# Scores of the differential attention from stacked high and low parts

## The chip, the cores and the metric

One core of one Trainium2 chip runs the whole program. The metric is device time in microseconds (us); it is given as the median of several runs. TensorE multiplies, VectorE, ScalarE and GpSimd work on tiles, and the SP queue (SyncE) issues most DMAs. Stationary weights are loaded into TensorE by instructions of their own, which overlap its products.

## What is computed

Two blocks of a transformer, one after the other, for 512 tokens and width 1024: a dilated attention, a differential attention, then an mLSTM with a recurrent branch, a sliding-window attention, two cross attentions and two feed-forward layers. The change touches the differential attention alone, 8 heads with two maps of 64 dimensions each:

```python
q = rope(q, pos).reshape(B, S, DIFF_HEADS, 2, DIFF_QK_DIM)   # S = 512, 8 heads, 2 maps, 64
k = rope(k, pos).reshape(B, S, DIFF_HEADS, 2, DIFF_QK_DIM)
s = jnp.einsum('bqhcd,bkhcd->bchqk', qblk, k) * scale        # qblk: a block of 128 queries
s = jnp.where(kpos[None, :] <= qpos[:, None], s, -jnp.inf)
p = jax.nn.softmax(s, axis=-1)
a = p[:, 0] - lam * p[:, 1]
o = jnp.einsum('bhqk,bkhd->bqhd', a, v)                      # then normalised, gated, projected
```

## The kernel before

**Projections.** All large products are made from two parts. A weight tile (128 x 1024 in float32, 512 KB, loaded in halves of 256 KB by the SP queue into one of two raw places) is copied by ScalarE to its high part (`wh`, in the format fp32r, which TensorE reads at one pass), and GpSimd subtracts that from the tile to give the low part (`wl`, `rest`, L563). TensorE then makes three products per 128 rows: high by high, high by low, low by high (`three`, L604), 24 products of 512 columns for a tile. Four tiles of the ring (`G_RING`) lie ready: the split of tile n + 3 is made while TensorE works on tile n. SP loads tile n + 5 once GpSimd is done with tile n + 3.

**Stages of the differential attention.** Stage L (0 to 7) works on four tiles: the queries, keys, values and gate of head L (j = 0 to 3). Beside it stands the attention of head A = L - 1, in four units u = 0 to 3 of 128 queries, each against (u + 1) * 128 keys, and the rest of head A - 1. Stages 1 and 2 are written out, 3 to 6 are a loop of two stages made twice, 7 is written out; `diff_last` is the end of heads 6 and 7 beside the start of the output projection. TensorE's order in a stage is: a tile of j, then values of unit j - 2, transposes of unit j - 1, scores of unit j. The scores of a unit are two products in plain float32, one for each map, over 64 rows each (`diff_scores`, L898, made by L661). Their banks are taken by VectorE, which adds the mask and takes the maximum (L2127), ScalarE makes the exponentials (L1478) and then copies the transposed weights (L1484), VectorE combines the maps' weights (`diff_weights`, L2325, its last operation is L2335), and TensorE transposes them (L668), for which it waits on VectorE. So a unit goes round all engines between its scores and the transposes one tile later.

**Rotation.** ScalarE takes the tile of queries or keys out of PSUM (L1497), SP swaps halves of 32 rows with four DMAs (`swap_halves`, L504), and VectorE makes three operations (`turn`: cosine L2158, sine L2162, difference L2164). The rotated queries and keys of a head have places of two heads (`fq(p)`, `fk(p)`). VectorE's order in `diff_stage` (L2347) is: values in, result of head A - 2, weights of unit 3 of head A - 1, gate, maximum and weights of unit 0, rotation of the queries, maximum and weights of unit 1, the norm of head A - 1 (L2288, L1980 to L1992) with the maximum of unit 2 inside, weights of unit 2, scaling of head A - 1 (L2308), and the rotation of the keys with the maximum of unit 3 inside it.

**Queues.** Each engine executes in its own order, so a wait holds all that stands behind it. ScalarE's order in a stage at j is: exponentials of unit j - 1, split of tile n + 3, taking tile j from PSUM, copying of transposed unit j - 1. GpSimd has nothing but the `rest` of each tile, two operations. SP has the loads, and behind loads 0 and 1 of a stage the swaps.

## Time and profile before

| | |
|---|---|
| time, median of 3 runs | 2352.15 us (2350.76 to 2353.95) |
| span of the profiled execution | 2348.8 us |
| TensorE products busy | 2307.0 us, 98% |
| weight loads busy | 1906.9 us, 81% |
| VectorE busy | 1454.6 us, 62% |
| ScalarE busy | 1213.6 us, 52% |
| GpSimd busy | 1201.3 us, 51% |
| SP queue | 28.1% of the 16 DMA engines' time |

The profiled execution is one run; the span is measured from its first to its last instruction. TensorE's products overlap each other, so their durations do not add up: what a product costs is the distance from start to start. The differential attention's stages lie between 634 us (stage 0) and 857 us, some 30 us each; its end goes on to about 893 us. "Stage 5" below is the stretch from about 793 to 823 us.

### The profile page before, as it was taken

The page shows a single profiled execution, that of the slowest core. Times are in us where ns is not written, and L with a number is a line of the kernel's source. Part 1 is how long each engine was busy: PE and PEld are TensorE (multiplying, and loading weights), DVE is VectorE, ACT ScalarE, POOL GpSimd, SP SyncE. Part 2 cuts the span into 40 slices and gives each one's busy share as a digit, 9 for nine tenths or more (in the row PEclk, how much of TensorE's full clock was granted, in tenths as well). Part 3 has the DMA queues.
Part 4 walks back from the last instruction along what each step waited for, and adds up shares of the span by engine and source line. Part 5 has one row for each costly group of instructions (what it writes and reads, how often), then busy time and mean ns, then how long its engine had stood idle before and what let it go on. Part 6 is the DMA issues. An engine that isn't in the chain of part 4 may idle for free.

```text
span 2348.8 us, 38915 instructions
## 1 busy us (share of the span) xinstructions
PE 2307.0 (98%) x13186; PEld 1906.9 (81%) x13186; DVE 1454.6 (62%) x2444; ACT 1213.6 (52%) x2606; POOL 1201.3 (51%) x834
## 2 busy tenths in 40 slices
PE   8999999999999999999999999999999999999998
PEld 7888787787877778778898988888766988988886
DVE  6555556545567776673454566787685514657686
ACT  5343334344655555654644754554576734645453
POOL 4444344442443334533662478786422742587885
PEclk9999999999999999999999999999999999999999
DMA  5333233331332222222431223232223431232231
GB/s 195 119 95 102 94 104 102 101 97 62 135 108 90 85 68 81 85 72 78 165 123 62 92 81 130 86 112 95 90 69 104 140 103 55 90 117 99 99 108 72
DMA packets 126555, 232.84 MB, mean 99 GB/s; under 512 B 17200, under 2 KB 17456, under 8 KB 126384
## 3 DMA queue, kind: packets, MB, share of 16 engines
q1 hardware_dynamic: 123536, 220.08, 28.1%
q10 hardware_dynamic: 2848, 10.49, 1.3%
q8 instruction: 106, 1.74, 0.3%
q14 instruction: 65, 0.53, 0.1%
HBM read 208.48 MB, written 2.10 MB: 90 GB/s over the span
## 4 chain that ended last, share of the span: by engine, by line
PE 63%; issue 18%; POOL 10%; DVE 5%; ACT 2%; DVEq 1%; ACTq 1%; POOLq 0%; DMA 0%
PE PS L604 55%; POOL wl L563 8%; PE PS L661 3%; PE PS L673 3%; POOL w L563 2%; PE PS L668 1%; PE PS L628 1%; DVE H L2094 1%; DVEq L1975 1%; DVE work L2127 0%; DVE ul L2084 0%; ACT work L1357 0%; DVEq L2128 0%; DVE work L2008 0%; ACT wh L1333 0%
## 5 line engine op out<-in xcount | busy, mean ns | idle before, releaser
L563 POOL TENSOR_TENSOR wl<-raw,wh 128x512 fp32r<-128x512 f32 x502 | 718.7, 1456 | 853.6 <-ACT wh L1333 458.0
L604 PE MATMUL PS<-uh,wh 128*128 128x512 f32 (+1 forms) x2088 | 763.3, 366 | 2.5 <-DVE ul L2027 0.9
L604 PE MATMUL PS<-uh,wl 128*128 128x512 f32 (+1 forms) x2088 | 747.2, 358 | 0.0
L604 PE MATMUL PS<-ul,wh 128*128 128x512 f32 (+1 forms) x2088 | 746.4, 357 | 0.0
L604 PEld LDWEIGHTS PS<-uh,wh 128*128 128x128 f32 x2088 | 395.7, 189 | 80.4 <-issue 14.8
L604 PEld LDWEIGHTS PS<-uh,wl 128*128 128x128 f32 x2088 | 395.4, 189 | 58.8
L604 PEld LDWEIGHTS PS<-ul,wh 128*128 128x128 f32 x2088 | 396.0, 190 | 53.5 <-issue 0.5
L563 POOL TENSOR_TENSOR wl<-diagonals,wh 128x512 fp32r<-128x512 f32 x212 | 295.8, 1420 | 181.0 <-ACT wh L1333 141.0
L1497 ACT ACTIVATE work<-PS 128x512 f32<-128x512 f32 (+1 forms) x152 | 87.4, 575 | 334.2 <-PE PS L604 256.4
L604 PE MATMUL PS<-wh,forms 128*128 128x512 f32 x784 | 241.4, 389 | 0.0
L1333 ACT ACTIVATE wh<-raw 128x512 fp32r<-128x512 f32 x312 | 178.7, 622 | 95.6 <-PE PS L604 86.0
L604 PE MATMUL PS<-wh,uh 128*128 128x512 f32 x448 | 179.7, 401 | 2.8 <-DVE ul L2084 2.7
L604 PE MATMUL PS<-wl,uh 128*128 128x512 f32 x448 | 175.2, 391 | 0.0
L604 PE MATMUL PS<-wh,ul 128*128 128x512 f32 x448 | 175.0, 391 | 0.0
L1333 ACT ACTIVATE wh<-diagonals 128x512 fp32r<-128x512 f32 x212 | 122.1, 623 | 99.6 <-PE PS L604 94.1
L604 PEld LDWEIGHTS PS<-wh,forms 128*128 128x128 f32 x784 | 147.1, 188 | 30.5
L2730 DVE TENSOR_TENSOR work<-work,PS 128x1024 f32<-128x1024 f32 x84 | 102.5, 1220 | 103.2 <-PE PS L604 102.0
L604 PE MATMUL PS<-wl,forms 128*128 128x512 f32 x392 | 152.5, 389 | 0.0
L1478 ACT ACTIVATE work<-work,stat 128x512 f32<-128x512 f32 (+3 forms) x160 | 97.4, 609 | 94.2 <-DVEq L2128 93.0
L661 PE MATMUL PS<-work 64*32 64x128 f32 (+8 forms) x1568 | 134.5, 351 | 3.7 <-DVEq L2128 2.9
L1318 ACT ACTIVATE wh<-raw 128x512 fp32r<-128x512 f32 x190 | 109.6, 624 | 14.3 <-issue 11.3
L604 PEld LDWEIGHTS PS<-wh,uh 128*128 128x128 f32 x448 | 84.5, 189 | 25.7 <-issue 9.5
(267 smaller groups left out, 3447.8 us busy)
## 6 DMA issues: line engine op xcount, KB each, us to landing
raw<-tiles_dram SPq DMA_DIRECT2D x534, 256.0 KB, 2.6
diagonals<-tiles_dram SPq DMA_DIRECT2D x212, 256.0 KB, 2.9
work<-work SPq DMA_DIRECT2D x296, 64.0 KB, 2.0
gB<-post_dram ACTq DMA_DIRECT2D x8, 512.0 KB, 3.8
H<-x_dram SPq DMA_DIRECT2D x4, 512.0 KB, 5.4
H<-x_dram ACTq DMA_DIRECT2D x4, 512.0 KB, 4.6
work<-mem_dram ACTq DMA_DIRECT2D x2, 1024.0 KB, 7.1
out_dram<-H ACTq DMA_DIRECT2D x4, 512.0 KB, 2.7
```

The lines of the kernel that those rows point to most:

```text
L563: nc.gpsimd.tensor_tensor(w_of(wl, slot)[:, hc], src[:, hc], w_of(wh, slot)[:, hc].bitcast(F32), ALU.subtract).then_inc(lo_ready, 1)
L604: last = nc.tensor.matmul(out, a, b, start=start and m == 0, stop=stop and m == 2, skip_group_check=goes_on)
L628: last = nc.tensor.transpose(half_ps(half, k, banks)[:, t * P:(t + 1) * P], xn[:, 2 * half + t, k * P:(k + 1) * P], ident)
L661: ins = nc.tensor.matmul(o, q, k, start=first, stop=last)
L668: last = nc.tensor.transpose(ps[:, n * P:(n + 1) * P], a, ident)
L673: last = nc.tensor.matmul(out, a, b, start=n == 0, stop=n == len(pairs) - 1)
L1318: nc.scalar.activation(w_of(wh, slot)[:, hc], raw[:, raw_slot, hc], ACT.Copy).then_inc(hi_ready, 1)
L1333: nc.scalar.activation(w_of(wh, slot)[:, hc], src[:, hc], ACT.Copy).then_inc(hi_ready, 1)
L1478: last = nc.scalar.activation(sm, sm, ACT.Exp, bias=bias, scale=-1.0, accum_out=d)
L1497: nc.scalar.activation(dst, PS[:, bank, 0:width], ACT.Copy).then_inc(lin_evac, 1)
L1975: v.drain()
L2730: v.tensor_tensor(sums[i], sums[i], region, ALU.add).then_inc(y_evac, 1)
```

## The change

High and low parts are also made of the rotated queries and keys. For each head ScalarE copies the rotated queries and, later, the rotated keys to their high parts (`high_part`), GpSimd subtracts to give the low parts (`low_part`, ahead of the `rest` of two of the four tiles), and SP makes four DMAs for each: `stack_queries` puts the high part of a map's 64 rows on one half of the 128 rows and the low part on the other, `stack_keys` puts both parts of a map's keys on both halves. A unit's scores are then four products over 128 rows in fp32r, two for each map: stack by high keys, and stack by low keys. Both wait for the stacks at unit 0. The rotated parts have one place each; the stacks have places of two heads, in the fifth slot of the weight ring and in `work`. SP waits for the parts ahead of the loads of j = 2 and j = 3. VectorE's rotation of the keys moves from the end of the stage to between the maximum and the weights of unit 1, all at one time, and the maximum of unit 3 stands alone at the end.

```diff
@@ -111,12 +111,16 @@
         colv = sb("colv", [P, NCOLS])
         rgw_sb = sb("rgw_sb", [P, 8, P])
         gB = sb("gB", [P, D])
+        with nc.sbuf_tensor("key_parts", [P, 2, S], F32R) as key_parts:
+            pass
         maskd = sb("maskd", [P, TT * 512], BF16)
         maskn = sb("maskn", [P, 768])
         stat = sb("stat", [P, 368])
 
 
         with nc.sbuf_tensor("work", [P, 16384], F32) as work:
+            pass
+        with nc.sbuf_tensor("work_parts", [P, 16384], F32R) as work_parts:
             pass
         forms = sb("forms", [P, 16, S], F32R)
         sb("work_rest", [P, 8192])
@@ -186,6 +190,10 @@
         hid_ready = sem("hid_ready")
         h_tile = sem("h_tile")
         head_done = sem("head_done")
+        parts_hi = sem("parts_hi")
+        parts_lo = sem("parts_lo")
+        queries_stacked = sem("queries_stacked")
+        keys_stacked = sem("keys_stacked")
         act_step = sem("act_step")
         dve_step = sem("dve_step")
         pe_step = sem("pe_step")
@@ -305,8 +313,10 @@
         dpt = H[:, :, :].rearrange("p n (h c) -> p n h c", h=2)
 
         def fraw(a): return wk(512 * (a % 2))
-        def fq(p): return wk(1024 + 512 * p)
-        def fk(p): return wk(2048 + 512 * p)
+        fq, fk = wk(1024), wk(1536)
+        query_parts = work_parts[:, 2048:3072].rearrange("p (c n) -> p c n", c=2)
+        def query_stack(p, m): return w5[:, p, 512 * m:512 * m + 512]
+        def key_stack(p): return work_parts[:, 11264 + 2048 * p:13312 + 2048 * p].rearrange("p (m c n) -> p m c n", m=2, c=2)
         def fv(p): return wk(3072 + 512 * p).rearrange("p (t n) -> p t n", t=TT)
         fvt = wk(4096)
         def fgate(p): return wk(4608 + 512 * p)
@@ -512,12 +522,36 @@
                         swap_halves(draw(j), j, i * 10 + (j + 1))
             for n in range(N_D + 5, BASE["diff"] + 5):
                 load(n, n % 2)
-            with sp.Fori(0, HP) as i:
-                for j in range(4):
-                    n = i * 4 + (BASE["diff"] + j + 5)
-                    load(n, (BASE["diff"] + j + 5) % 2)
-                    if j < 2:
-                        swap_halves(fraw(j), j, i * 4 + (LIN["diff"] + j + 1))
+            def stack_queries(p, parts):
+
+                sp.wait_ge(parts_lo, parts)
+                for m in range(2):
+                    for c in range(2):
+                        to = 64 * (m ^ c)
+                        sp.dma_start(query_stack(p, m)[to:to + 64, :].bitcast(F32),
+                                     query_parts[64 * m:64 * m + 64, c, :].bitcast(F32))\
+                            .then_inc(queries_stacked, 16)
+
+            def stack_keys(p, parts):
+
+                sp.wait_ge(parts_lo, parts)
+                for m in range(2):
+                    for to in (0, 64):
+                        sp.dma_start(key_stack(p)[to:to + 64, m, :, :].bitcast(F32),
+                                     key_parts[64 * m:64 * m + 64, :, :].bitcast(F32))\
+                            .then_inc(keys_stacked, 16)
+
+            with sp.Fori(0, HP // 2) as i:
+                for p in range(2):
+                    for j in range(4):
+                        n = i * 8 + (BASE["diff"] + 4 * p + j + 5)
+                        if j == 2:
+                            stack_queries(p, i * 4 + (2 * p + 1))
+                        if j == 3:
+                            stack_keys(p, i * 4 + (2 * p + 2))
+                        load(n, (BASE["diff"] + j + 5) % 2)
+                        if j < 2:
+                            swap_halves(fraw(j), j, i * 8 + (LIN["diff"] + 4 * p + j + 1))
             def loads(first, end):
 
                 back = first - load_of(first)
@@ -582,7 +616,21 @@
                     rest(n, slot_of(n), form_source(n)[0])
 
             in_units = BASE["sw"] + 9
-            rests(N_D, BASE["x0"])
+            def low_part(parts, src, n):
+
+                pool.wait_ge(parts_hi, n)
+                nc.gpsimd.tensor_tensor(parts[:, 1, :], src, parts[:, 0, :].bitcast(F32), ALU.subtract).then_inc(parts_lo, 1)
+
+            d = BASE["diff"]
+            rests(N_D, d + 3)
+            with pool.Fori(0, HP) as i:
+                for j in range(4):
+                    if j == 2:
+                        low_part(query_parts, fq, i * 2 + 1)
+                    if j == 3:
+                        low_part(key_parts, fk, i * 2 + 2)
+                    rest(i * 4 + (d + 3 + j), slot_of(d + 3 + j), raw_of_tile(d + 3 + j))
+            rests(d + 3 + 4 * HP, BASE["x0"])
             rests(BASE["x0"], BASE["ff0"])
             ff_rests(0)
             rests(BASE["sw"], in_units)
@@ -897,9 +945,12 @@
 
             def diff_scores(A, p, u):
                 w = (u + 1) * P
+                if u == 0:
+                    pe.wait_ge(queries_stacked, A * 64 + 64)
+                    pe.wait_ge(keys_stacked, A * 64 + 64)
                 scores(A * 4 + (UNIT["diff"] + u),
-                       [(PS[:, SB0 + m, 0:w], fq(p)[64 * m:64 * m + 64, u * P:w], fk(p)[64 * m:64 * m + 64, 0:w], True, True)
-                        for m in range(2)])
+                       [(PS[:, SB0 + m, 0:w], query_stack(p, m)[:, u * P:w], key_stack(p)[:, m, c, 0:w],
+                         c == 0, c == 1) for m in range(2) for c in range(2)])
 
             def diff_stage(L, A, par):
 
@@ -1598,6 +1649,11 @@
             def diff_pt(A, u):
                 pt(A * 4 + (UNIT["diff"] + u), fpt(u)[:, 0:(u + 1) * P], PS[:, TB0, 0:(u + 1) * P])
 
+            def high_part(parts, src, turned):
+
+                act.wait_ge(aux_taken, turned)
+                nc.scalar.activation(parts[:, 0, :], src, ACT.Copy).then_inc(parts_hi, 1)
+
             def diff_stage(L, A, par):
                 ap = 1 - par
                 former = A is not None and not (isinstance(A, int) and A == 0)
@@ -1608,6 +1664,8 @@
                         diff_exps(A - 1, par, 3)
                     n = L * 4 + (BASE["diff"] + j)
                     first = isinstance(L, int) and L == 0
+                    if j == 2:
+                        high_part(query_parts, fq, L * 3 + (AUX["diff"] + 1))
                     if not (first and j == 0):
                         split(n + 3, (slot_of(BASE["diff"]) + j + 3) % G_RING, (j + 3) % 2,
                               L * 2 + (BASE["diff"] // 2 + (j + 3) // 2 + 1), G_RING)
@@ -1627,6 +1685,8 @@
                         diff_pt(A - 1, 3)
                     if A is not None and j >= 1:
                         diff_pt(A, j - 1)
+                    if j == 2:
+                        high_part(key_parts, fk, L * 3 + (AUX["diff"] + 2))
                     if former and j == 1:
                         diff_squares(A - 1, par)
 
@@ -2336,8 +2396,8 @@
                                        ALU.mult, ALU.add)
                 v.drain().then_inc(probs_ready, 1)
 
-            def diff_rotate(L, a, par, between=None):
-                turn((fk if a else fq)(par), fraw(a), a, L * 4 + (LIN["diff"] + a + 1), L + 25, ftmp, between=between)
+            def diff_rotate(L, a):
+                turn(fk if a else fq, fraw(a), a, L * 4 + (LIN["diff"] + a + 1), L + 25, ftmp)
 
             def diff_values_in(A, p):
 
@@ -2356,9 +2416,11 @@
                     silu(fgate(ap), fgraw, fgexp, A * 4 + (LIN["diff"] + 4))
                     diff_max(A, 0)
                     diff_weights(A, ap, 0)
-                diff_rotate(L, 0, par)
+                diff_rotate(L, 0)
                 if A is not None:
                     diff_max(A, 1)
+                diff_rotate(L, 1)
+                if A is not None:
                     diff_weights(A, ap, 1)
                     if former:
                         diff_norm(A - 1, par, between=lambda: diff_max(A, 2))
@@ -2367,7 +2429,7 @@
                     diff_weights(A, ap, 2)
                     if former:
                         diff_scaled(A - 1, par)
-                diff_rotate(L, 1, par, between=None if A is None else lambda: last_max(L, A))
+                    last_max(L, A)
 
             def last_max(L, A):
```

## Rows read from the trace of the kernel before

**Rows 1.** page, its head: span of the profiled execution

```profile
span 2348.8 us, 38915 instructions
```

**Rows 2.** table of stretches, a stretch of one stage's length; busy us (instructions) per engine, granted clock, DMA share, GB/s

```profile
802.00:832.00 30.00, 30.00 (x153) 23.56 (x151) 22.25 (x58) 15.95 (x43) 11.04 (x8) 1.00 0.27 88
```

**Rows 3.** chain that ended last, in order of time, stage 5: start us, us, what

```profile
814.09 0.85 PE PS L661 x4
...
814.93 5.68 PE PS L604 x24
...
821.38 1.06 PE PS L661 x4
```

**Rows 4.** the same chain in stage 0, products of 256 columns

```profile
634.20 11.77 PE PS L604 x96
```

**Rows 5.** list by time, TensorE, stage 5: start us, us, engine, line, operation, tiles

```profile
813.70 0.38 PE L668 MATMUL PS<-cst,work 128*128 128x128 f32 x2
...
820.89 0.49 PE L668 MATMUL PS<-cst,work 128*128 128x128 f32 x3
```

**Rows 6.** list by time, VectorE, stage 5; in brackets idle before, and releaser

```profile
806.83 0.69 DVE L2164 TENSOR_TENSOR work<-work 128x512 f32<-128x512 f32 x1
...
811.02 0.16 DVE L2329 RECIPROCAL stat<-stat 128x1 f32<-128x1 f32 x1 [1.97 <-ACTq L1479]
...
811.62 0.49 DVE L2335 SCALAR_TENSOR_TENSOR work<-work,stat 128x256 f32<-128x256 f32 x1
...
812.23 1.05 DVE L2288 TENSOR_SCALAR stat<-stat 128x4 f32<-128x4 f32 x1
...
813.36 1.15 DVE L1980 TENSOR_SCALAR stat<-stat 128x4 int32<-128x4 int32 x1
...
814.99 0.55 DVE L2127 CUSTOM_DVE_ANT_0 work<-PS,maskn 128x384 f32<-128x384 f32 x1 [0.16 <-issue]
...
818.95 1.05 DVE L2335 SCALAR_TENSOR_TENSOR work<-work,stat 128x384 f32<-128x384 f32 x1
```

**Rows 7.** list by time, ScalarE, stage 5

```profile
811.12 1.16 ACT L1318 ACTIVATE wh<-raw 128x512 fp32r<-128x512 f32 x2 [0.15 <-issue]
...
816.09 0.62 ACT L1478 ACTIVATE work<-work,stat 128x384 f32<-128x384 f32 x1 [1.51 <-DVEq L2128]
```

**Rows 8.** list by time, GpSimd, stage 5

```profile
811.83 2.66 POOL L563 TENSOR_TENSOR wl<-raw,wh 128x512 fp32r<-128x512 f32 x2 [5.62 <-ACT wh L1318]
```

**Rows 9.** list by time, SP queue, stage 5: swap of the keys' halves

```profile
806.99 2.41 SPq L504 DMA_DIRECT2D work<-work  x4
```

**Rows 10.** list by time, SP queue, stage 0: swaps of queries and keys

```profile
638.05 2.42 SPq L504 DMA_DIRECT2D work<-work  x4
...
641.80 3.11 SPq L504 DMA_DIRECT2D work<-work  x4
```

**Rows 11.** list by time, VectorE, stage 0: first use of the swapped queries

```profile
641.91 1.44 DVE L2162 TENSOR_TENSOR work<-work,cst 128x512 f32<-128x512 f32 x1 [3.16 <-DMA work<-work]
```

**Rows 12.** list by time, VectorE, stage 7: a product of 4 numbers

```profile
848.40 1.10 DVE L1992 SCALAR_TENSOR_TENSOR stat<-stat 128x4 f32<-128x4 f32 x1
```

**Rows 13.** list by time, GpSimd, stage 7

```profile
848.17 2.55 POOL L563 TENSOR_TENSOR wl<-raw,wh 128x512 fp32r<-128x512 f32 x2 [3.91 <-ACT wh L1318]
```

**Rows 14.** page, DMA issues: KB each, median us to landing

```profile
raw<-tiles_dram SPq DMA_DIRECT2D x534, 256.0 KB, 2.6
```

**Rows 15.** list by time, ScalarE, stage 1: split

```profile
661.29 1.16 ACT L1318 ACTIVATE wh<-raw 128x512 fp32r<-128x512 f32 x2 [0.15 <-issue]
```

**Rows 16.** list by time, SP queue, stage 1: swap of the keys' halves

```profile
658.69 2.42 SPq L504 DMA_DIRECT2D work<-work  x4
```

**Rows 17.** list by time, TensorE, stage 1: first scores, transposes of unit 1

```profile
651.81 0.49 PE L661 MATMUL PS<-work 64*128 64x128 f32 x4
...
664.46 0.38 PE L668 MATMUL PS<-cst,work 128*128 128x128 f32 x2
```

**Rows 18.** list by time, TensorE, end of the phase: first scores of head 7

```profile
858.31 0.49 PE L661 MATMUL PS<-work 64*128 64x128 f32 x4 [0.43 <-DVE work L2345]
```

## The prediction

> **What bounds the kernel now.** I read the page first for the span of the profiled execution [rows 1], then the table of stretches [rows 2]: in a stretch of one stage of the differential attention, TensorE is busy for all 30.00 us, VectorE for 22.25, ScalarE for 15.95 and GpSimd for 11.04, at a granted clock of 1.00, that is 2.4 GHz. So a stage of 30 us is bound by TensorE's own instructions, and the change can act in two ways only: it changes how long TensorE works, or it makes TensorE wait for something that is ready in time today. The chain that ended last, taken in order of time [rows 3, 4], gives TensorE's pitches. The lists of instructions by engine [rows 5 to 10] give what stands before its two tightest waits, and [rows 11 to 18] single places, the beginning and the end of the phase.
>
> **Scores on TensorE.** Today a unit is two products (4 instructions, each product taking two). Those of 512 keys take 1.06 us and those of 384 take 0.85 [rows 3]: 0.21 less for 128 columns. By that step 256 keys take 0.64 and 128 take 0.43, 2.98 us a head. After the change there are four products over 128 rows in the projections' format. A projection product of 512 columns has a pitch of 5.68/24 = 0.237 us [rows 3], one of 256 columns 11.77/96 = 0.123 [rows 4]. Between them 384 columns are 0.180 (middle). For 128 columns no row exists: above, the 0.123 of 256 columns; below, 0.066, the slope of the two pitches carried on. I take 0.11, near the upper row, as a weight load of the same size is needed. Four times each: 0.95 + 0.72 + 0.49 + 0.44 = 2.60. That saves 0.38 us a head, 3.0 us for eight; with the lower bound of the 128 columns 4.4 us, and nothing at all if a product of 512 columns came out at 1.06/4 = 0.265 and the others alike.
>
> Why so little: the number of instructions stays the same. Today's unit of 512 keys is four instructions of 1.06/4 = 0.265 us, afterwards it is four of 0.237. The Trainium skill says (FP8 and Floating Point Precision, TensorE Precision Notes) that true FP32 takes four passes, eight for the two maps; at a pass of 0.237 that would be 1.90 us, and the change would save 0.95. The row's 1.06 goes against that count taken alone, and agrees with what the skill says beside it (TensorEngine Tiling (Array Packing), Overview), that products with a contraction of at most 64 can run side by side, up to twice as fast.
>
> **The new path of the keys, in the steady stage.** VectorE's order is changed: it rotates the keys right after the maximum of unit 1 and before the weights of unit 1. ScalarE copies the high parts, GpSimd subtracts, the SP queue copies. All of it is put in front of, or in between, work that TensorE waits for:
> - Keys' halves are swapped from 806.99 on [rows 9]. In stage 0 such a swap, issued at 638.05, was usable at 641.91 [rows 10, 11], 3.86 us later, so here at 810.85. Two operations of 0.69 [rows 6] follow: 810.85 to 812.3. Today VectorE is idle in this place for 1.97 us and begins the weights at 811.02 [rows 6]; now it begins them at 812.4, 1.4 later.
> - ScalarE's copy of the queries (1.16/2 = 0.6) takes the place of the split at 811.12 [rows 7], so GpSimd's subtraction of the queries is ready where that of the weights starts now, at 811.83 [rows 8]. One GpSimd operation is 2.66/2 = 1.3.
> - These two engines shut each other out. A product of 4 numbers, elsewhere 0.16, took 1.10 us where GpSimd had started its pair 0.2 us before [rows 12, 13]; two scalar operations on 4 numbers took 1.05 and 1.15 at 812.23 and 813.36, each ending with one of GpSimd's two operations [rows 6, 8]. The rule of the Trainium skill, SBUF — State Buffer, Who interferes with whom, is an exclusive lock for the whole instruction, taken by whoever issues first; by that rule the terms here would be the same, and it adds that an operation of VectorE with at most one input in SBUF, outside its two-port modes, stays free of it.
> - So: GpSimd's queries run 812.3 to 813.6; the weights' last operation, due 0.6 behind their first [rows 6], at 813.0, runs 813.6 to 814.1. TensorE's transposes of unit 1, at 813.70 today [rows 5], start at 814.2: 0.5 late. The two scalar operations now meet the two subtractions of the weight tile, 814.1 to 815.4 and 815.4 to 816.7 (three GpSimd operations in a row instead of two), so the second ends at 816.75 where it ended at 814.51. The maximum of unit 2 starts 0.48 behind it, at 817.2 for 814.99 [rows 6]: 2.2 late, less some 0.1 that it waits today. All behind it (the exponentials, the root, the weights of unit 2 that ended at 820.0) moves by 2.1 to 822.1, and TensorE's transposes of unit 2 from 820.89 [rows 5] to 822.2: 1.3 us late in all, the 0.5 included.
> - Cost: 1.3 us in each of the six stages that also normalise a head before (stages 2 to 7): +7.8. Bounds: 0, if the GpSimd operation of the queries misses the weights' last operation; 2.0, if it also gets in before the second rotation operation (only 0.2 us apart: 811.6 against 811.83).
> - Then what TensorE saves between the swap and the wait is no gain. Kept are 512-column units in all stages and all of head 7: 0.11 x 7 + 0.38 = 1.1, so -1.2 with a little of unit 0.
>
> **Where the new steps cost nothing.** The stacks: GpSimd's keys are done at about 818, four issues of 0.6 each take 2.4 us and a landing of 2.6 (a load of the same 256 KB [rows 14]) gives 823.5; the scores of unit 0 come near 830. Cover 6.5 us. SP waits for the parts ahead of two loads; those go out some 2 us later than now, while their tile is split 8 us later. ScalarE's copy of the keys falls into its idle time of 1.51 us before the exponentials of unit 2 [rows 7], and if that were taken, those would start 0.6 later.
>
> **Stage 1** has no squares of a former head, so ScalarE is earlier: its split is at 661.29, while the swap goes out at 658.69 [rows 15, 16], usable at 662.55. GpSimd has the queries from 662.0 to 663.3, then alternates: first rotation operation to 664.0, GpSimd 665.3, second 666.0, GpSimd 667.2, weights 667.7. Transposes of unit 1 at 664.46 [rows 17] would start at 667.8: +3.3 (bounds 0 and 3.5).
>
> **Stage 0** has no attention beside it, so the path of the keys is bare. Keys' swap is issued from 641.80 for 3.11 us [rows 10], usable near 646.4. With GpSimd at the query part and a weight tile between, rotated at 649.5; ScalarE's high part 650.2; it then still has a split, and the gate at 652 with a table load, 654.1; GpSimd's part 651.6; four issues to 654.0, landed 656.4. Scores of unit 0 are at 651.81 today [rows 17]: +4.5 (bounds 1.5, if nothing collides, and 6).
>
> **End of the phase:** the wait of 0.43 before the first scores of head 7 [rows 18] goes, as the rotation no longer stands in front of it: -0.4 (bounds 0 and -1).
>
> **Sum:** -1.2 + 7.8 + 3.3 + 4.5 - 0.4 = +14.0 us. The profiled execution has a span of 2348.8 us; the median of the runs shown, 2352.15, lies 3.35 above it, which I keep. 2352.15 + 14.0 = 2366.2, given as 2366.
>
> **Rivals.**
> - *Covered.* GpSimd's extra operations fall into VectorE's gaps. Then only stage 0 pays: 4.5 - 3.0 = +1.5, 2353.7. For it: VectorE is idle 7.7 us in a stage. Against it: the idle parts are waits that the new steps fill, and the tight wait of unit 2 has 0.8 us to spare only. Chance 0.21.
> - *Faster.* The keys' stacks are made behind work that hides them even in stage 0, so TensorE waits for nothing new, and the scores save what they can: 4.4 us with 128 columns at their lower bound, and 1 at the end of the phase, 2352.15 - 5.4 = 2346.8. It decides if the weights of unit 1 are ready before 813.7, that is, if nothing of GpSimd stands before them, and if in stage 0 the keys land before 652. (If scores fell to half, 1.5 us a head, it would be 12 us, 2340; the pitch of 0.237 speaks against it.) Chance 0.07.
> - *Heavier.* GpSimd wins the second rotation operation in each stage (2.0 in place of 1.3: +4.2) and the copies of 256 KB within SBUF land late: 2366 + 4 to + 10, 2370 to 2376. The copies decide from the point where keys land 6.5 us later than worked out. Chance 0.17.
> - *It does not do what it says:* four products of 128 rows could have a longer pitch than a projection's. Then scores lose 0.1 to 0.2 us a unit, up to +5; it is within the range.
>
> **How the numbers follow.** My case has a chance of 0.55, from 2358 to 2371. A measurement can tell about 0.2% (4.7 us) from no change, so same is 2347.4 to 2356.9: it holds *covered*: 0.21. Faster 0.07, slower 0.72. The range goes from 2350 (covered with a small stage 0) to 2376 (heavier).
>
> **What would show it.** After the change: TensorE idle before the transposes of units 1 and 2 with a drain of VectorE as releaser, together some 1.3 us a stage, where [rows 5] name no idle time; the first scores waiting for a DMA once, for about 4 us; short VectorE operations of over 1 us beside GpSimd's; score instructions with pitches 0.11 to 0.24 us. It is wrong if TensorE's waits before the transposes stay as they are, or if the scores of every stage wait for the stacked keys.

## The result and the profile after

The changed kernel takes 2365.06 us, the median of five runs (2363.96 to 2368.58), against 2352.3 for the kernel before (2350.76 to 2353.95, five runs): +12.8 us, a ratio of 1.0059 [1.0048, 1.007]. The forecast was 2366.0, in a range of 2350 to 2376, with 0.72 on slower. The total was met; its terms were not, and two of them missed in opposite directions.

The page of the changed kernel, its head, its row of engines and the DMA issues that answer to [rows 1, 14]:

```profile
span 2366.8 us, 39047 instructions
PE 2303.9 (97%) x13186; PEld 1918.3 (81%) x13186; DVE 1457.2 (62%) x2444; ACT 1222.6 (52%) x2622; POOL 1226.6 (52%) x850
...
raw<-tiles_dram SPq DMA_DIRECT2D x534, 256.0 KB, 2.8
work_parts<-key_parts SPq DMA_DIRECT2D x32, 256.0 KB, 4.5
```

TensorE is busy for 3.1 us less than before and the span is 18 us longer: the time is idle time of TensorE. This profiled execution, at 2368.58, is the longest of the five, 3.5 us above their median, so I don't compare spans but a stretch inside them, called the phase from here on: from the transposes of the values in stage 0 to the last transposes ahead of the output projection. The lists by time of TensorE, first before, then after:

```profile
645.81 0.60 PE L933 MATMUL PS<-cst,work 128*128 128x128 f32 x4
...
912.94 1.09 PE L628 MATMUL PS<-cst,work 128*128 128x128 f32 x8 [0.70 <-DVE work L2008]
```

```profile
645.52 0.60 PE L984 MATMUL PS<-cst,work 128*128 128x128 f32 x4
...
925.49 1.09 PE L676 MATMUL PS<-cst,work 128*128 128x128 f32 x8 [0.71 <-DVE work L2068]
```

267.13 us before, 279.97 after: +12.84, as much as the medians differ by. The spans of these two executions differ by 5 us more. That lies behind the phase, where the kernels are alike: 1435.9 us to the end before, 1441.3 after, and 1434 to 1439 in the nine other kernels below. 3.25 us of it are one wait of TensorE at 1600.55; one of the other traces has such a wait too, at another place. So I put it down to the execution and not to the change. What TensorE waits for in the phase, by the grouped view of waits from 630 to 930 (us in total, times, longest), before and after:

```profile
PE PS L604 <- DVE ul L2084: 2.7, 4, 1.3
...
PE PS L668 <- DVEq L2337: 0.8, 3, 0.3
```

```profile
PE PS L716 <- DVEq L2397: 13.2, 12, 2.2
...
PE PS L709 <- DMA work_parts<-key_parts: 6.2, 1, 6.2
...
PE PS L652 <- DVE ul L2144: 2.3, 3, 1.0
```

L716 are the transposes of the weights (L668 before), L709 the scores. Two places carry the loss: one wait for the keys' stacks, and twelve waits for the drain behind the weights' last operation, the instruction with which VectorE reports them as done.

**Stage 0.** The list of TensorE; the first scores, then products of the tile behind them (L652):

```profile
657.75 1.08 PE L709 MATMUL PS<-work_parts,w 128*128 128x128 f32 x4 [6.16 <-DMA work_parts<-key_parts]
...
661.30 0.63 PE L652 MATMUL PS<-uh,wh 128*128 128x512 f32 x1
661.73 0.63 PE L652 MATMUL PS<-ul,wh 128*128 128x512 f32 x1
...
663.01 0.40 PE L652 MATMUL PS<-ul,wh 128*128 128x512 f32 x1
663.25 0.40 PE L652 MATMUL PS<-uh,wl 128*128 128x512 f32 x1
```

The table of stretches for the same place (busy us of PE, PEld, DVE, ACT, POOL, then the granted clock, DMA share, GB/s):

```profile
652.00:656.00 4.00, 0.00 (x0) 0.00 (x0) 0.91 (x1) 2.37 (x5) 3.56 (x3) 1.00 0.99 220
656.00:660.00 4.00, 2.25 (x7) 2.01 (x8) 0.51 (x4) 0.55 (x3) 0.10 (x1) 0.52 0.91 269
```

The wait has a second price. In the stretch from 656 on, most of which lies behind it, the granted clock is 0.52, about the lower level of 1.2 GHz, and products stand 0.43 us apart (661.30, 661.73) in place of 0.24 (663.01, 663.25). Ten products at 0.2 us more and a first unit of 0.89 (657.75 to 658.64) for 0.48 make 2.4 us. The stacks are late as worked out, and later. The SP queue issues the four copies:

```profile
650.73 3.17 SPq L540 DMA_DIRECT2D work_parts<-key_parts  x4
```

They are all issued by 654, as expected, and the scores start 3.85 us behind that, where I had a landing of 2.6; the DMA engines are 99% busy from 652 to 656.

**Stage 6, as an example of the steady stage.** TensorE, then VectorE and GpSimd of the changed kernel; these answer to [rows 5, 6, 8]:

```profile
826.72 0.44 PE L716 MATMUL PS<-cst,work 128*128 128x128 f32 x2 [0.29 <-DVEq L2397]
...
835.28 0.55 PE L716 MATMUL PS<-cst,work 128*128 128x128 f32 x3 [1.52 <-DVEq L2397]
```

```profile
823.74 0.69 DVE L2222 TENSOR_TENSOR work<-work,cst 128x512 f32<-128x512 f32 x1 [1.05 <-DMA work<-work]
...
825.92 0.71 DVE L2395 SCALAR_TENSOR_TENSOR work<-work,stat 128x256 f32<-128x256 f32 x1
826.75 1.05 DVE L2348 TENSOR_SCALAR stat<-stat 128x4 f32<-128x4 f32 x1
827.88 1.17 DVE L2040 TENSOR_SCALAR stat<-stat 128x4 int32<-128x4 int32 x1
...
829.20 1.10 DVE L2043 TENSOR_SCALAR stat<-stat 128x4 int32<-128x4 int32 x1
```

```profile
824.77 1.58 POOL L622 TENSOR_TENSOR work_parts<-work,work_parts 128x512 fp32r<-128x512 f32 x1 [5.54 <-ACT work_parts L1655]
826.31 2.71 POOL L597 TENSOR_TENSOR wl<-raw,wh 128x512 fp32r<-128x512 f32 x2
828.99 1.29 POOL L622 TENSOR_TENSOR key_parts<-work,key_parts 128x512 fp32r<-128x512 f32 x1
```

VectorE waits for the swapped keys (1.05), rotates, and comes to the weights of unit 1 at 825.32, while GpSimd makes the low part of the queries. Four GpSimd operations now stand in a row, the queries' low part, two of the tile, the keys' low part, and each holds one short operation of VectorE: 0.71 for 0.49 at 825.92, then 1.05, 1.17 and 1.10 for operations on 4 numbers that take 0.16 elsewhere. The maximum of unit 2 comes at 830.22, and the transposes of unit 2 wait for 1.52 us. I had followed three operations of the row; the last, at 829.20 beside the keys' part, is new. The rule of the Trainium skill that the forecast leaned on (SBUF — State Buffer, Who interferes with whom: an exclusive lock for the whole instruction) has the trace with it here: the operations of 1.05, 1.17 and 1.10 end within 0.15 us of the end of the GpSimd operation beside them.

Stages 4 to 7 are like this one. Stages 2 and 3 are not; VectorE, then GpSimd in stage 3:

```profile
732.22 1.75 DVE L2224 TENSOR_TENSOR work<-work 128x512 f32<-128x512 f32 x1
```

```profile
732.13 1.30 POOL L622 TENSOR_TENSOR work_parts<-work,work_parts 128x512 fp32r<-128x512 f32 x1 [5.18 <-ACT work_parts L1655]
```

Here GpSimd starts the queries' part 0.09 us before VectorE's last rotation operation and holds it (1.75 for 0.69; 1.82 in stage 2). In stage 6 that part starts 0.26 us behind the rotation operation (824.51), which takes its 0.69, and holds the weights' last operation. In stages 2 and 3 the tile's two subtractions then hold the weights' last operation (0.68) and the first of the small ones (1.05); the other small ones are done before the keys' part starts. So the loss is one wait of 1.68 us (1.56 in stage 2) before the transposes of unit 1, and none before unit 2.

### The profile page after: what moved, and what is told of

Read it like the earlier page. It is cut to its first block, busy times and chain, and to the rows that moved or that the text cites. A ratio compares the mean times of both kernels' runs of the same rounds, so it can differ in the third digit from the quotient of the medians.

```text
span 2366.8 us, 39047 instructions
## 1 busy us (share of the span) xinstructions
PE 2303.9 (97%) x13186; PEld 1918.3 (81%) x13186; DVE 1457.2 (62%) x2444; ACT 1222.6 (52%) x2622; POOL 1226.6 (52%) x850
## 4 chain that ended last, share of the span: by engine, by line
PE 55%; issue 23%; POOL 12%; DVE 5%; ACT 2%; DVEq 1%; ACTq 1%; DMA 0%; POOLq 0%; SPq 0%
PE PS L652 48%; POOL wl L597 10%; PE PS L721 2%; PE PS L709 2%; POOL w L597 2%; PE PS L716 1%; PE PS L676 1%; DVE H L2154 1%; DVEq L2035 1%; DVE work L2187 0%; DVEq L2188 0%; DVE work L2395 0%; DVE ul L2144 0%; ACT work L1408 0%; DVE ul L2087 0%
## 5 line engine op out<-in xcount | busy, mean ns | idle before, releaser
L652 PE MATMUL PS<-uh,wh 128*128 128x512 f32 (+1 forms) x2088 | 762.7, 365 | 2.0 <-DVE ul L2087 0.9
L652 PE MATMUL PS<-uh,wl 128*128 128x512 f32 (+1 forms) x2088 | 747.9, 358 | 0.0
L652 PE MATMUL PS<-ul,wh 128*128 128x512 f32 (+1 forms) x2088 | 747.6, 358 | 0.0
L652 PEld LDWEIGHTS PS<-uh,wh 128*128 128x128 f32 x2088 | 396.6, 190 | 73.7 <-issue 11.4
L652 PEld LDWEIGHTS PS<-uh,wl 128*128 128x128 f32 x2088 | 396.1, 190 | 58.8
L652 PEld LDWEIGHTS PS<-ul,wh 128*128 128x128 f32 x2088 | 397.0, 190 | 53.8 <-issue 0.5
L652 PE MATMUL PS<-wh,forms 128*128 128x512 f32 x784 | 242.5, 390 | 3.3 <-issue 3.3
L652 PE MATMUL PS<-wh,uh 128*128 128x512 f32 x448 | 179.1, 400 | 2.3 <-DVE ul L2144 2.3
L652 PEld LDWEIGHTS PS<-wh,forms 128*128 128x128 f32 x784 | 147.7, 188 | 34.3 <-issue 3.6
L652 PE MATMUL PS<-wl,uh 128*128 128x512 f32 x448 | 174.9, 390 | 0.0
L652 PE MATMUL PS<-wh,ul 128*128 128x512 f32 x448 | 174.6, 390 | 0.0
L652 PE MATMUL PS<-wl,forms 128*128 128x512 f32 x392 | 153.2, 391 | 0.0
L709 PE MATMUL PS<-work 64*32 64x32 f32 (+7 forms) x1440 | 108.6, 340 | 3.3 <-DVEq L2188 3.0
L2222 DVE TENSOR_TENSOR work<-work,cst 128x512 f32<-128x512 f32 x64 | 94.5, 1476 | 21.2 <-DMA work<-work 21.1
```

The costliest lines, as they stand in the source:

```text
L652: last = nc.tensor.matmul(out, a, b, start=start and m == 0, stop=stop and m == 2, skip_group_check=goes_on)
L709: ins = nc.tensor.matmul(o, q, k, start=first, stop=last)
L2222: v.tensor_tensor(placed(dst), plain(swp(a)), plain(sinT), ALU.mult)
```

## The experiments

All numbers at a glance. "Phase" is the stretch defined above, in the one profiled execution of each, less the 267.13 of the kernel before.

| kernel | median us | before, beside it | ratio | phase |
|---|---|---|---|---|
| scores alone | 2346.62 | 2351.84 | 0.998 [0.9971, 0.9989] | -4.3 |
| order alone | 2354.34 | 2351.84 | 1.0012 [1.0003, 1.0021] | +3.5 |
| parts by ScalarE | 2355.14 | 2351.84 | 1.0019 [1.0009, 1.0029] | +4.6 |
| three products, no stacks | 2357.51 | 2351.84 | 1.0029 [1.0019, 1.0038] | +5.2 |
| scores of head 0 set free | 2365.53 | 2351.93 | 1.0055 [1.004, 1.0071] | +12.7 |
| weights first | 2376.1 | 2351.93 | 1.0097 [1.0081, 1.0112] | +25.5 |
| head 0 plain | 2358.52 | 2355.44 | 1.0021 [1.0005, 1.0037] | +6.8 |
| queries by VectorE | 2364.35 | 2355.44 | 1.0037 [1.0024, 1.0051] | +7.7 |
| mended | 2349.22 | 2351.93 | 0.9989 [0.998, 0.9998] | -3.7 |

### Scores alone: what the products are worth

On the kernel before:

```diff
-  [(PS[:, SB0 + m, 0:w], fq(p)[64 * m:64 * m + 64, u * P:w], fk(p)[64 * m:64 * m + 64, 0:w], True, True)
-   for m in range(2)])
+  [(PS[:, SB0 + m, 0:w], w5[:, 0, 512 * m + u * P:512 * m + w], w5[:, c, 0:w], c == 0, c == 1)
+   for m in range(2) for c in range(2)])
```

> The kernel before with the scores' products alone changed: four products of 128 rows in fp32r for each unit, but with both operands read from weight tiles that lie still, so the scores of all eight heads are left out and replaced by other numbers; no parts, no stacks, VectorE's old order. Theory (the products themselves save 0.38 us a head): 3.0 us less than before, 2349.3 us (0.998 to 1.000), a unit of 512 keys at 0.95 us and one of 128 at 0.44. Rival (half the passes, half the time): 12 us less, 2340. Rival (the new format has a longer pitch than the projections' and is what costs the time): up to 5 us more.

Measured: 2346.62, 5.2 us below the kernel before, where 3.0 were expected. TensorE around the scores of unit 2, the kernel before and this one; the rows PEld are the weight loads:

```profile
814.02 0.92 PE L661 MATMUL PS<-work 64*128 64x384 f32 x4
814.86 0.50 PE L604 MATMUL PS<-uh,wh 128*128 128x512 f32 x1
815.20 0.39 PE L604 MATMUL PS<-ul,wh 128*128 128x512 f32 x1
...
814.86 0.19 PEld L604 LDWEIGHTS PS<-uh,wh 128*128 128x128 f32 x1 [0.55 <-POOL wl L563]
```

```profile
809.82 0.38 PE L668 MATMUL PS<-cst,work 128*128 128x128 f32 x2
809.96 0.95 PE L661 MATMUL PS<-w 128*128 128x384 f32 x4
810.75 0.39 PE L604 MATMUL PS<-uh,wh 128*128 128x512 f32 x1
810.97 0.40 PE L604 MATMUL PS<-ul,wh 128*128 128x512 f32 x1
...
810.57 0.19 PEld L604 LDWEIGHTS PS<-uh,wh 128*128 128x128 f32 x1
```

The unit itself is hardly shorter: 814.02 to 814.86 is 0.84, 809.96 to 810.75 is 0.79. The gain lies at its seams, that is, between its products and those ahead of and behind them. From the transposes to the scores it is 0.32 before (813.70 in [rows 5] to 814.02) and 0.14 now; behind the scores the first product of a tile keeps the second waiting for 0.34, now 0.22. Before, the weights of that first product are loaded only at 814.86, when it should start, and the weight loads stood idle for 0.55; now they are loaded 0.18 ahead. From the transposes to the second product it is 1.50 before and 1.15 now. The same for the units of 128, 256 and 512 keys gives 0.16, 0.35 and 0.28 saved: with the 0.35, 1.14 us a stage. The units' own durations give 0.10 of that. The 9.1 us of eight such stages don't all arrive: the trace has 3.3 us of longer waits for VectorE, and with the 4.3 that the phase is shorter that makes 7.6, or 0.95 a head.

### Order alone: VectorE rotates the keys before the weights of unit 1

On the kernel before:

```diff
                 if A is not None:
                     diff_max(A, 1)
+                diff_rotate(L, 1, par)
+                if A is not None:
                     diff_weights(A, ap, 1)
...
-                diff_rotate(L, 1, par, between=None if A is None else lambda: last_max(L, A))
+                    last_max(L, A)
```

> The kernel before with VectorE's order alone changed: the keys are rotated between the maximum and the weights of unit 1, the maximum of unit 3 stands alone; plain float32 scores, no parts. Theory (both the order and GpSimd's extra operations are needed for the whole loss): TensorE waits some 0.5 us before the transposes of unit 1 and at most 0.5 before those of unit 2, 3 to 5 us in six stages, 2355 to 2357, less 1 us that comes back at the end of the phase. Rival (the order alone makes the steady loss): 1.5 to 1.9 us a stage, +9 to +11, 2362. Rival (only GpSimd's operations do it): no waits, 2351 to 2352.

Measured: 2354.34, 2.5 us above the kernel before, at the lower end. The total fits, its parts don't: a wait of some 0.5 us was expected in each of six stages. Before the transposes there are only two waits in the phase, 1.29 us in stage 3 and this one in stage 1, shown with the stretch behind it:

```profile
667.70 0.41 PE L668 MATMUL PS<-cst,work 128*128 128x128 f32 x2 [2.31 <-DVEq L2337]
```

```profile
667.70:671.70 4.00, 4.00 (x11) 2.35 (x12) 1.04 (x4) 1.24 (x4) 0.00 (x0) 0.57 0.04 13
```

So the order takes the reserve away (in stage 1 more than that, and the clock with it), and in five of the six steady stages something else has to be added before TensorE waits.

### Parts by ScalarE: is it GpSimd

On the changed kernel; `low_part` on GpSimd is empty:

```diff
+            def second_copy(parts, src):
+                nc.scalar.activation(parts[:, 1, :], src, ACT.Copy).then_inc(parts_lo, 1)
...
+                    if j == 2:
+                        second_copy(query_parts, fq)
...
+                        second_copy(key_parts, fk)
```

> The changed kernel with GpSimd's two subtractions a stage taken away; ScalarE makes a second copy in their place, so the low parts are left out (a copy of the whole value stands there, and the scores are wrong by a factor). VectorE's order, stacks and waits stay. Theory (three GpSimd operations in a row in front of VectorE's small scalar operations make the wait before the transposes of unit 2): that wait of 1.5 us falls to 0.3 or less, the one before unit 1 stays near 0.4 to 0.6, the whole time falls by 5 to 8 us to 2357 to 2360. Rival (the order alone): waits stay at 1.8 us a stage, 2364 to 2366. Rival (ScalarE's extra copies are as bad): 2365 or more.

Measured: 2355.14, 9 to 10 us below the changed kernel (8.2 in the phase) where 5 to 8 were expected, with the same stacks and their copies. The waits before unit 2 are gone, those before unit 1 are like this one in every later stage:

```profile
823.64 0.44 PE L715 MATMUL PS<-cst,work 128*128 128x128 f32 x2 [0.51 <-DVEq L2403]
```

The wait of stage 0 (5.49) and that of stage 1 (2.52) remain. That supports the theory: of the 10.8 us that TensorE waits before transposes in stages 2 to 7 of the changed kernel, 3.0 are left without GpSimd's two subtractions, although the SP queue and its copies are the same and ScalarE has two copies more.

### Three products without stacks

On the kernel before: high and low parts of queries and keys, no doubling, three products per map over 64 rows, the two maps in turn, VectorE's old order.

```diff
+  [(PS[:, SB0 + m, 0:w], qparts(p)[64 * m:64 * m + 64, a, u * P:w],
+    kparts(p)[64 * m:64 * m + 64, b, 0:w], n == 0, n == 2)
+   for n, (a, b) in enumerate(((0, 0), (0, 1), (1, 0))) for m in range(2)])
```

> Another way to the same scores: high and low parts, but no stacks and no DMAs; three products for each map over its 64 rows (high by high, high by low, low by high, as in the projections), the two maps' products alternating; VectorE's old order; ScalarE copies the queries' high part before the squares, and the keys' at the start of the next stage. Theory (waits come from the moved rotation, from where GpSimd's operations lie and from the keys' DMAs, and two maps run beside each other): a unit of 512 keys costs 3 x 0.237 = 0.71 us for 1.06 before, 1.0 us saved a head, waits of under 0.5 us a stage: 2344 to 2349. Rival (any GpSimd operation more in a stage costs VectorE 1.3 us before a transposition): +1 us a stage, 2352. Rival (products of 64 rows in this format don't run beside each other): 1.4 us for a unit of 512, +6 us, 2358.

A miss: 2357.51 instead of a gain. TensorE, unit 0 of one stage:

```profile
805.80 0.38 PE L689 MATMUL PS<-cst,work 128*128 128x128 f32 x2
806.11 0.55 PE L682 MATMUL PS<-work_parts 64*128 64x128 f32 x6
806.59 0.51 PE L625 MATMUL PS<-uh,wh 128*128 128x512 f32 x1
806.93 0.39 PE L625 MATMUL PS<-ul,wh 128*128 128x512 f32 x1
```

Two things follow. The seams stay, 0.31 and 0.34, although the products are in fp32r: they belong to the shape of 64 rows, not to plain float32. And GpSimd's parts cost the weights again: eleven waits of 5.3 us in all before the transposes, 1.6 us for the parts in stage 0, and 1.7 before the first scores of head 7, which start at 866.98, just behind GpSimd's part of its keys (865.61 to 866.88). The waits outweigh units that are shorter by 0.3 us a stage.

### Scores of head 0 set free: does stage 0 pay alone

On the changed kernel:

```diff
+                if isinstance(A, int) and A == 0:
+                    scores(A * 4 + (UNIT["diff"] + u),
+                           [(PS[:, SB0 + m, 0:w], uh[:, m, u * P:w], uh[:, 2 + c, 0:w],
+                              c == 0, c == 1) for m in range(2) for c in range(2)])
+                    return
```

> The changed kernel, but the scores of head 0 read operands that lie still (the projections' input), so TensorE does not wait for the first stacks; head 0's scores are left out by that. All parts, stacks and DMAs stay. Theory (the one wait of 6.2 us in front of the first scores, and the half clock that TensorE shows for ten products behind it, 0.43 us apart for 0.23, are both caused by the late keys of head 0): 6.2 + 2.1 + 0.4 us go, 2365 - 8.7 = 2356, and the products behind the first scores stand 0.23 apart at granted clock 1.00. Rival (the lower clock there has another cause): only 6 go, 2359, and the products stay 0.43 apart. Rival (the time comes back as another wait in stage 1): 2361 or more.

Measured: 2365.53, no gain against the changed kernel; the rival held. TensorE in stage 1, then VectorE, then the SP queue:

```profile
674.28 0.66 PE L716 MATMUL PS<-cst,work 128*128 128x128 f32 x2 [5.49 <-DVEq L2402]
```

```profile
666.22 0.69 DVE L2227 TENSOR_TENSOR work<-work,cst 128x512 f32<-128x512 f32 x1 [5.52 <-DMA work<-work]
```

```profile
657.61 3.65 SPq L463 DMA_DIRECT2D raw<-tiles_dram  x4
661.37 3.02 SPq L514 DMA_DIRECT2D work<-work  x4
```

The stacks of head 0 hold more than the scores: behind them in the SP queue stand the next tiles' loads and then the swap of the queries. Those come late, VectorE waits 5.52 us for the swap, and TensorE 5.49 for VectorE; the low clock moves along (0.50 from 674.28 to 678.28). The forecast's sentence that the stacks "cost nothing", with two loads some 2 us later, is true of the steady stage only.

### Weights first: the rotation taken apart

On the changed kernel, the weights of unit 1 between the cosine and the rest of the keys' rotation:

```diff
-                diff_rotate(L, 1)
+                diff_rotate(L, 1, between=None if A is None else lambda: diff_weights(A, ap, 1))
                 if A is not None:
-                    diff_weights(A, ap, 1)
```

> The changed kernel with one move in VectorE's order: the weights of unit 1 stand between the first operation of the keys' rotation and the other two. Everything is computed. Theory (rotation, small operations and GpSimd's four operations compete for one stretch of 13 us): the wait before the transposes of unit 1 (0.4, in stage 1 2.2) goes, the one before unit 2 grows from 1.5 to 2.0 to 3.0 us a stage: 2362 to 2368, and stage 1 gives back 2. Rival (the moved rotation in front of the weights is all there is to it): both waits go, 2354. Rival (the keys' stacks become late and the scores of unit 0 wait): 2370.

Measured: 2376.1, for 2362 to 2368. The waits are as large as expected, the time is not. TensorE in stage 3, then the stretch behind this wait and the one behind the equal wait of stage 5:

```profile
747.03 0.55 PE L716 MATMUL PS<-cst,work 128*128 128x128 f32 x3 [3.07 <-DVEq L2397]
```

```profile
747.00:751.00 4.00, 3.97 (x16) 3.52 (x17) 3.05 (x10) 0.92 (x2) 1.09 (x1) 0.58 0.51 146
...
814.20:818.20 4.00, 4.00 (x23) 3.46 (x24) 3.57 (x11) 1.40 (x4) 1.04 (x1) 1.00 0.49 141
```

Behind five of the six waits of 2.9 to 3.1 us the clock stands at 0.57 to 0.65, behind one at 1.00. The stages with the drop are 33.4 to 33.6 us long, the one without (814.18 to 846.12) 31.9: 1.6 us, half as much again as the wait. The repair moved the wait from unit 1 to unit 2 and made it one long wait instead of two short ones.

### Head 0 plain, queries by VectorE: the two causes apart

Head 0 plain, on the changed kernel (and no parts or stacks of head 0 on any queue):

```diff
+                if isinstance(A, int) and A == 0:
+                    scores(UNIT["diff"] + u,
+                           [(PS[:, SB0 + m, 0:w], fq0[64 * m:64 * m + 64, u * P:w], fk0[64 * m:64 * m + 64, 0:w],
+                             True, True) for m in range(2)])
+                    return
```

> The changed kernel, but head 0 keeps its scores of before: two products in plain float32 from rotated queries and keys in places of their own, with no parts and no stacks made in stage 0. All later heads as in the changed kernel. Theory (stage 0 costs 8 us: the bare path of the keys and the low clock behind the wait): TensorE's wait of 6.2 us before the first scores is gone, the granted clock stays at 1.00 there, the waits of stages 1 to 7 are the changed kernel's (2.2 in stage 1, 1.6 to 2.0 in each later one), and the time is 2357, between 2355 and 2359. Rival (the time comes back in stage 1, as it did when only the scores of head 0 were set free): a wait of 4 us or more before the transposes of unit 1 in stage 1, and 2361 or more.

Queries by VectorE, on the changed kernel:

```diff
+                turn(fk if a else fq, fraw(a), a, L * 4 + (LIN["diff"] + a + 1), L + 25, ftmp,
+                     between=(lambda: query_low(L)) if a else None)
...
+            def query_low(L):
+                dve.wait_ge(parts_hi, L * 2 + 1)
+                v.tensor_tensor(query_parts[:, 1, :], fq, query_parts[:, 0, :].bitcast(F32), ALU.subtract)\
+                    .then_inc(queries_lo, 1)
```

> The changed kernel, but the low part of the queries is made by VectorE between the cosine and the sine of the keys' rotation (ScalarE makes the high part one tile earlier); GpSimd makes the keys' low part alone. Theory (the third GpSimd operation beside VectorE's short ones costs the steady stages their time): waits before the transposes of unit 1 fall to 0.4 to 1.0 us and those before unit 2 vanish, a stage is some 1.1 us shorter than the changed kernel's 30.9; the wait of some 6 us in stage 0 with the low clock behind it stays. Time 2358, between 2356 and 2360. Rival (VectorE's longer order costs what GpSimd's lock did): the waits before unit 1 grow to 2 us, the stage stays at 30.6 or more, and the time is 2363 or more. Together with the other kernel of this pair: if the two causes are separate, their savings add up to the difference between the changed kernel and the one that has both repairs, 2349.2.

Head 0 plain: 2358.52, the phase 6.0 us shorter than the changed kernel's. No wait in stage 0. But its wait in stage 1 did what the changed kernel's 2.22 had not, it let the clock fall:

```profile
668.22 0.41 PE L721 MATMUL PS<-cst,work 128*128 128x128 f32 x2 [2.46 <-DVEq L2407]
```

```profile
668.00:672.00 4.00, 3.79 (x11) 2.19 (x12) 1.08 (x5) 1.73 (x5) 1.27 (x1) 0.60 0.47 142
```

Queries by VectorE: the median, 2364.35, is above its range of 2356 to 2360; by the ratio to the kernel beside it, which was itself 3 us longer here, it is +8.7 us, 5.2 below what the changed kernel has by its own ratio. The number lies in the rival's range, the waits are those of the theory. In the trace the waits before unit 1 are 0.46 to 0.93 us, as expected, and a stage is 29.6 us (705.12 to 853.32, five stages). Its waits before unit 2 vanish save for one of 1.08 in the last stage, and 1.43 stand in the end of the phase. So both causes are there, each worth 5 to 6 us of the phase, and in the phase they don't add up to the repair of both: 6.0 and 5.1 against 16.6. Of the 5.4 us between, 2.2 are the changed kernel's wait in stage 1, which neither removes and the next kernel does, and 1.9 the longer wait and the low clock that head 0 plain got in that place (0.24 and 1.6); 1.3 are not placed. These are single executions. By the ratios of the times the two are worth 8.9 and 5.2 us, against 16.5 for both, and with intervals of 3 to 4 us either way that shows no shortfall.

### Mended: both, and stage 1 in the old order

Head 0 keeps its plain scores; VectorE makes the queries' low part while it waits for the swapped keys; in stage 1 the weights of unit 1 stay ahead of the rotation:

```diff
+                early = isinstance(L, int) and L == 1
+                if early:
+                    diff_weights(A, ap, 1)
                 diff_rotate(L, 1)
                 if A is not None:
-                    diff_weights(A, ap, 1)
+                    if not early:
+                        diff_weights(A, ap, 1)
```

> A version meant to beat both, everything computed: head 0's scores stay plain float32 and wait for no stack; in the other heads the queries' low part is made by VectorE in the idle time before the swapped keys land, ScalarE copies the queries' high part right behind their halves' use in j = 1, GpSimd makes the keys' low part alone; in stage 1 the weights of unit 1 come before the rotation. Theory (products in the projections' format save 1.1 us a stage, 0.3 in the unit and 0.8 at its edges; the losses are the first stacks, stage 1 and the GpSimd operations): no wait in stages 0 and 1, 0.5 us before the transposes of unit 1 in the others, 0.5 us less a stage than before: 2346 to 2349 (ratio 0.997 to 0.999). Rival (GpSimd's one operation for the keys still blocks a small operation of VectorE): 1.0 more a stage, 2353 to 2356. Rival (the two tight stacks make the scores of unit 0 wait): over 2356.

Measured: 2349.22, at the upper end of the theory's range, and 0.9989 [0.998, 0.9998] of the kernel before: 2.7 us faster, a gain that its interval only just keeps apart from none, and 16 us faster than the changed kernel. GpSimd in a steady stage:

```profile
811.85 2.71 POOL L603 TENSOR_TENSOR wl<-raw,wh 128x512 fp32r<-128x512 f32 x2 [6.12 <-ACT wh L1378]
815.04 1.30 POOL L628 TENSOR_TENSOR key_parts<-work,key_parts 128x512 fp32r<-128x512 f32 x1 [0.48 <-ACT key_parts L1664]
```

GpSimd has two operations and one more in place of four in a row; eight waits of 4.6 us in all are left before the transposes, where the changed kernel has 13.2 in twelve.

**Does it add up?** The phase from its parts, for three kernels. Scores alone gave 7.6 us saved by the products for eight heads; take it for the others. Changed kernel: waits before transposes +12.4 (13.2 less 0.8), before scores +5.8 (6.2 less 0.4), for `ul` (a low part that VectorE makes near the end of the phase) -0.4, clock +2.4, products -7.6: +12.6, measured +12.8. Parts by ScalarE: waits before transposes +5.0, before scores +5.1, for `ul` -0.4, clock +2.4, another wait +0.2, products -7.6: +4.7, measured +4.6. Mended, with seven heads: +3.8, -0.4, -0.4, products -6.7: -3.7, measured -3.7.

## Why the prediction came out as it did

Term by term, predicted and read in the traces. The starts of unit 3's scores in successive stages give the split: head 0's lies at 672.07 before and 682.03 after, head 6's at 851.76 and 866.56. The 2.2 of stage 1 is its wait alone, and the 8.0 is what is left up to the first of these points: 8.5 up to that wait, less 0.5 that the products of head 0 save behind it.

| term | predicted | measured |
|---|---|---|
| stage 0 | +4.5 | +8.0 |
| stage 1 | +3.3 | +2.2 |
| stages 2 to 7, scores included | +6.6 | +4.8 |
| end of the phase | -0.4 | -2.25 |
| sum | +14.0 | +12.8 |

- **Stage 0: mechanism right, size wrong, a term missing.** The bare path of the keys and the one wait for a DMA are there. The landing of 2.6 us was taken from the loads [rows 14]; a stack copy takes 4.5 at the median, and the wait is 6.16. (The forecast's own 654.0 and 2.6 make 656.6, where it has 656.4; in the same way its 823.5 for the steady stage should be 823.0, which decides nothing.) The clock that falls behind so long a wait, 2.4 us, stands in no step of the forecast.
- **Stage 1:** the alternation of GpSimd and VectorE was half right, its price of 3.3 too high by 1.1. The swapped keys came at 670.94, when the queries' part (from 669.77) was almost over, so it did not hold the first operation behind the swap (0.69); the tile's two subtractions, from 671.02, held the second (1.61) and the weights' last (0.68). Order alone shows that a wait of this size needs no GpSimd part, since it had 2.31 with the tiles' subtractions alone. What I put down to the parts was mostly the order.
- **The scores: the step that failed.** "That saves 0.38 us a head" rested on the durations of the units, and these were about right: four products take 0.48, 0.56, 0.79 and 1.01 or 1.02 us, 2.84 in all, against 2.60 forecast, so even the 0.38 was 0.1. What the sum lacked were the seams, 1.04 us a head. The rival that the format's pitch is longer than a projection's was half right: the unit of 128 keys came out at 0.48 where I had 0.44, that of 256 at 0.56 where I had 0.49.
- **What is kept of it: wrong too.** I held that savings between the swap and the wait are no gain. The waits are indeed larger than the forecast's 1.3, 1.8 to 1.9 in stages 4 to 7 (0.3 to 0.4 before unit 1, 1.5 before unit 2), 1.6 and 1.7 in stages 2 and 3. But a stage got longer by 0.54 to 1.09 us only: about 0.8 net, where 1.1 was forecast. In stages 4 to 7 the larger gross wait comes with GpSimd's fourth operation, which I had put "at about 818", behind VectorE's short ones; it ran into the last of them. In stages 2 and 3 it comes with the held rotation operation, which the forecast had only as a bound and in *heavier*. So a gain too small and a wait too small offset each other.
- **Steady stage, the mechanism: right for stages 4 to 7.** The releaser is VectorE's drain, short operations take over 1 us beside GpSimd's, the queries' part holds the weights' last operation (0.71 for 0.49). Parts by ScalarE took GpSimd's part out and 9 to 10 us with it (8.2 of the phase).
- **Stacks in the steady stages: covered, as said.** No scores after head 0 wait for them. "Where the new steps cost nothing" was wrong for stage 0, where the SP queue carries the delay on to stage 1; it costs nothing only as long as the scores wait anyway.
- **End: -2.25 for -0.4.** 1.1 are the seams and units of head 7, 0.43 the wait that goes, 0.4 shorter waits for `ul`. The other 0.3 is not placed.
- **The rivals.** *Covered* failed on the tight wait, as its own counter-argument had it. *Faster* named the two conditions, no GpSimd operation before the weights and keys landed before 652; the mended kernel meets the first mostly and goes round the second, and runs at 2349.2. *Heavier* had the late landing of the copies right as a fact (4.5 for 2.6), but with one stage exposed it cost some 1.4 us (657.75 for 656.4), within the 8.0. Its other half, that GpSimd wins the second rotation operation, came true in two of the six stages, at 1.6 and 1.7 us and not 2.0.

## What to carry to other kernels

Read what a product costs from the last product before it to the second one behind it, not from its own pitch: a change of shape pays, or costs, at the weight loads beside it. Where one engine's operations hold another's short ones, count how many stand in a row and what waits at the end of the row; moving one of them onto the held engine, into a wait it has anyway, was worth about 5 us here for eight operations of 0.7 us. A path that is covered in the steady stage has to be worked out again for the first stage, with everything behind it in its queue, and a wait there can cost more than itself because of the clock.

## What the runs showed of the hardware that was not expected

- **Seams of products over 64 rows.** Full-array weight loads behind them start when the product should (idle 0.55 before), 0.34 to the next product in place of 0.22, and 0.32 in place of 0.14 ahead of them; in fp32r as in plain float32. That the load can't run beside products over part of the rows is what the rows suggest; no run separates it from other reasons.
- **The clock behind a wait.** After waits of 5.5 to 6.4 us it stood at 0.50 in the next 4 us, in stage 0 or in stage 1. After 2.9 to 3.1 it fell five times in six, to 0.57 to 0.65 there; after 2.31 and 2.46 it fell to 0.57, after 2.22 and 2.52 it stayed at 1.00. So the length of the wait alone does not decide; what does is open.
- **Copies within SBUF.** The stacks' copies of 256 KB over 64 rows took 4.5 us to land at the median, loads of 256 KB from memory 2.8 in the same run, the queries' copies of 128 KB 2.3. Whether the rows, the place or the other traffic makes the difference is not shown.
